# The order of ScalarE's work in a fused attention loop: evictions, the two parts of the rates, keys scaled by halves

### What is the reference?

```python
q = (rmsnorm_2(c_q, q_norm_g) @ w_uq).reshape(B, S, N_HEADS, QK_DIM)
kv = (rmsnorm_2(c_kv, kv_norm_g) @ w_ukv).reshape(B, S, N_HEADS, QK_NOPE + V_DIM)
k_nope, v = kv[..., :QK_NOPE], kv[..., QK_NOPE:]
k = jnp.concatenate([k_nope, k_pe_h], axis=-1)
q = rmsnorm_2(q, qk_q_g)
k = rmsnorm_2(k, qk_k_g)
...
for s0 in range(0, S, Q_BLOCK):
    e = s0 + Q_BLOCK
    s = jnp.einsum("bqhd,bkhd->bhqk", q[:, s0:e], k[:, :e]).astype(jnp.float32) * scale
    mask = jnp.arange(e)[None, :] <= (s0 + jnp.arange(Q_BLOCK))[:, None]
    p = jax.nn.softmax(jnp.where(mask, s, -jnp.inf), axis=-1).astype(v.dtype)
    outs.append(jnp.einsum("bhqk,bkhd->bqhd", p, v[:, :e]))
```

### What was edited?

ScalarE's step is reordered. In step 7 it empties the first half of the next key before the exponent instead of at the end of the step; the first halves of the rotary part and of the query, and the values of a step's first place, are emptied before the copies of the transposed rates instead of behind them. The function that computed logarithm and exponent in step 4, ahead of the copies, becomes two: the logarithms at the end of step 4, the exponents in step 5. VectorE scales own and shared keys together, by halves of 512 tokens, the first half in step 6, the second in step 7 (before: own keys in step 5, shared keys in step 6, each in one piece); the query's scales move from step 5 to step 6. TensorE waits for the second half of the keys only ahead of the scores of block 4.

```diff
--- before.py
+++ after.py
@@ -2481,17 +2481,14 @@
                 st.settle()
                 tt(qrot[:, p % 2, :], qrot[:, p % 2, :], qs[:, :], ALU.add).then_inc(rotated, 1)
 
-            def scale_keys(g):
-                u = g % 2
+            def scale_keys(g, f):
+                u, rows = g % 2, slice(64 * (g % 2), 64 * (g % 2) + 64)
                 dve.wait_ge(roots_ready, 2 * g + 1)
                 dve.wait_ge(k_evicted, 2 * g + 2)
-                st(tt(k_g[:, u, :], k_g[:, u, :], k_sq[:, :], ALU.mult))
-
-            def scale_shared(g):
-                u, rows = g % 2, slice(64 * (g % 2), 64 * (g % 2) + 64)
+                st(tt(k_g[:, u, fs(f)], k_g[:, u, fs(f)], k_sq[:, fs(f)], ALU.mult))
                 if g >= 2:
                     dve.wait_ge(score_ready, NQ * (g - 1))
-                st(tt(k_r[rows, u, :], krot[rows, :], k_sq[rows, :], ALU.mult))
+                st(tt(k_r[rows, u, fs(f)], krot[rows, fs(f)], k_sq[rows, fs(f)], ALU.mult))
                 st.settle()
                 dve.sem_inc(k_ready, 1)
 
@@ -2556,9 +2553,9 @@
             dve.wait_ge(kv_root_ready, 1)
             dve.wait_ge(krot_loaded, 16)
             st.link(tt(krot[:, :], krot[:, :], kv_root, ALU.mult))
-            scale_keys(0)
-            scale_shared(0)
             query_scales(0)
+            for f in range(2):
+                scale_keys(0, f)
             low_weights(1)
             low_values(1)
             for n, (h, b) in enumerate(every):
@@ -2581,14 +2578,15 @@
                 if b == 4 and g % 2 == 0:
                     rotate_sin(g // 2)
                 if b == 5:
-                    scale_keys(g)
-                    query_scales(g)
                     if g % 2 == 0:
                         rotate_sum(g // 2)
                 if b == 6:
-                    scale_shared(g)
+                    scale_keys(g, 0)
+                    query_scales(g)
                     if g + 1 < H:
                         low_weights(g + 1)
+                if b == 7:
+                    scale_keys(g, 1)
             normalise(*every[-1])
             for last in every[-3:]:
                 outputs(*last)
@@ -2623,7 +2621,7 @@
             def take_key(g, f):
                 act.wait_ge(k_made, 2 * g + f + 1)
                 if g:
-                    act.wait_ge(k_ready, g)
+                    act.wait_ge(k_ready, 2 * g - 1 + f)
                 if g >= 2:
                     act.wait_ge(score_ready, NQ * (g - 1))
                 nc.scalar.activation(k_sq[:, fs(f)], k_bank(g, f), ACT.Square).then_inc(k_squared, 1)
@@ -2644,11 +2642,13 @@
                 nc.scalar.activation(v_tok[:, 4 * i:4 * i + 4, t * P:(t + 1) * P], v_bank(j).rearrange("p (h d) -> p h d", h=4), ACT.Copy,
                                      scale=kv_inv[:, t:t + 1]).then_inc(v_copied, 1)
 
-            def roots(g):
+            def logarithms(g):
                 act.wait_ge(s_read, 2 * g + 2)
                 nc.scalar.activation(k_sq[:, :], k_sq[:, :], ACT.Ln).then_inc(logs_ready, 1)
                 act.wait_ge(mean_ready, g + 1)
                 nc.scalar.activation(q_root[:, :], q_mean[:, :], ACT.Ln).then_inc(logs_ready, 1)
+
+            def rates(g):
                 act.wait_ge(logs_ready, 2 * g + 2)
                 nc.scalar.activation(k_sq[:, :], k_sq[:, :], ACT.Exp, scale=-0.5).then_inc(roots_ready, 1)
                 if g:
@@ -2698,7 +2698,8 @@
                 evict_values(j)
             act.wait_ge(key_mean_ready, 1)
             nc.scalar.activation(kv_root, kv_mean, ACT.Sqrt).then_inc(kv_root_ready, 1)
-            roots(0)
+            logarithms(0)
+            rates(0)
             for j in range(NQ // 2, NQ):
                 evict_values(j)
             high_weights(1)
@@ -2706,6 +2707,8 @@
             take_key(1, 0)
             for n, (h, b) in enumerate(every):
                 g = h + 1
+                if b == 7 and g + 1 < H:
+                    take_key(g + 1, 0)
                 probs(h, b)
                 if b == 0 and g < H:
                     take_key(g, 1)
@@ -2713,26 +2716,26 @@
                     take_rotary(g // 2, 1)
                 if b == 2 and g < H:
                     take_query(g, 1)
-                if b == 4 and g < H:
-                    roots(g)
                 if b and (h, b - 1, 1) in late_v:
                     evict_values(late_v[h, b - 1, 1])
-                if n >= 1:
-                    copies(*every[n - 1])
+                if b == 5 and g < H:
+                    rates(g)
                 if b == 0 and g < H and g % 2 == 0:
                     take_rotary(g // 2, 0)
                 if b == 1 and g < H:
                     take_query(g, 0)
+                if (h, b, 0) in late_v:
+                    evict_values(late_v[h, b, 0])
+                if n >= 1:
+                    copies(*every[n - 1])
+                if b == 4 and g < H:
+                    logarithms(g)
                 if b == 5 and g + 1 < H:
                     high_weights(g + 1)
-                if b == 7 and g + 1 < H:
-                    take_key(g + 1, 0)
                 if g == H and 2 <= b < 6:
                     m = b - 2
                     act.wait_ge(ahead_loaded[m], 16)
                     nc.scalar.copy(to_split[m][2], to_split[m][1]).then_inc(ahead_hi, 1)
-                if (h, b, 0) in late_v:
-                    evict_values(late_v[h, b, 0])
             copies(*every[-1])
 
         @block.tensor
@@ -2816,8 +2819,9 @@
             def scores(h, b):
                 n = NQ * h + b
                 u, hu = n % 2, h % 2
+                if b % 4 == 0:
+                    pe.wait_ge(k_ready, 2 * h + 1 + b // 4)
                 if b == 0:
-                    pe.wait_ge(k_ready, h + 1)
                     pe.wait_ge(q_evicted, 2 * h + 2)
                     pe.wait_ge(rotated, h // 2 + 1)
                 if n >= 2:
```

### What does the profiler show before the change?

One profiled execution on the slowest core, in us unless ns is written; L12 is line 12 of the kernel. 1 busy time (PEld: TensorE's weight loads), 2 busy tenths in 40 slices (PEclk: granted clock), 3 DMA queues, 4 the chain that ended last, 5 costly groups with the idle time before them and its releaser, 6 DMA issues. The chain is left out here.

```text
span 3390.2 us, 46544 instructions
## 1 busy us (share of the span) xinstructions
PE 3089.7 (91%) x19662; PEld 2275.2 (67%) x19662; DVE 1530.9 (45%) x2256; ACT 993.1 (29%) x1447; POOL 266.2 (8%) x347
## 2 busy tenths in 40 slices
PE   8999789988999999999999998888889978888886
PEld 6778568877788888887787785666678753333333
DVE  5657344454566346654544454445543442111113
ACT  5333233232223222332433324444532211000000
POOL 0221012121000000000000000000001001111111
PEclk9999799999999999999999999999999998989898
DMA  3332341214333443344222223000154458999998
GB/s 128 118 131 97 127 135 48 58 34 163 101 100 94 135 132 95 98 124 146 97 75 75 81 87 109 18 27 22 38 204 166 174 210 330 423 423 424 423 387 348
DMA packets 140695, 526.06 MB, mean 155 GB/s; under 512 B 19681, under 2 KB 52129, under 8 KB 121417
## 3 DMA queue, kind: packets, MB, share of 16 engines
q1 hardware_dynamic: 102304, 411.06, 33.1%
q0 software_dynamic: 33056, 100.73, 8.0%
q10 hardware_dynamic: 5128, 11.30, 0.9%
HBM read 450.51 MB, written 90.34 MB: 160 GB/s over the span
## 5 line engine op out<-in xcount | busy, mean ns | idle before, releaser
L1388 ACT CAST have_w_hi<-have_w_raw 128x1024 fp32r<-128x1024 f32 (+1 forms) x144 | 148.0, 1028 | 478.7 <-PE ff_acc L55 475.9
L53 PE MATMUL ff_acc<-have_x_hi,have_w_hi 128*128 128x512 f32 x704 | 274.6, 390 | 2.0 <-DVE have_w_lo L1526 2.0
L55 PE MATMUL ff_acc<-have_x_hi,have_w_lo 128*128 128x512 f32 x704 | 273.9, 389 | 0.0
L54 PE MATMUL ff_acc<-have_x_lo,have_w_hi 128*128 128x512 f32 x704 | 273.9, 389 | 0.0
L1526 DVE TENSOR_TENSOR have_w_lo<-have_w_raw,have_w_hi 128x1024 fp32r<-128x1024 f32 (+1 forms) x144 | 171.9, 1194 | 149.5 <-ACT have_w_hi L1388 148.6
L53 PE MATMUL in_acc<-in_x_hi,in_w_hi 128*128 128x512 f32 x432 | 174.8, 405 | 16.6 <-DVE in_x_lo L1210 14.6
L55 PE MATMUL in_acc<-in_x_hi,in_w_lo 128*128 128x512 f32 x432 | 169.3, 392 | 0.0
L54 PE MATMUL in_acc<-in_x_lo,in_w_hi 128*128 128x512 f32 x432 | 169.2, 392 | 0.0
L3597 DVE TENSOR_TENSOR ex_h<-ex_ap,ex_s 128x256 f32<-128x256 f32 x34 | 14.4, 425 | 337.0 <-ACT ex_s L3563 337.0
L53 PE MATMUL ff_acc<-ff_rest,have_w_hi 128*128 128x512 f32 x416 | 164.5, 395 | 0.0
L55 PE MATMUL ff_acc<-ff_rest,have_w_lo 128*128 128x512 f32 x416 | 164.1, 394 | 0.0
(11 more groups left out here) (665 smaller groups left out, 6514.7 us busy)
## 6 DMA issues: line engine op xcount, KB each, us to landing
wide_b_lo<-in_w SPq DMA_DIRECT2D x24, 2048.0 KB, 39.9
wide_a_lo<-in_ew SPq DMA_DIRECT2D x48, 1024.0 KB, 38.2
wide_a_hi<-in_w SPq DMA_DIRECT2D x24, 2048.0 KB, 35.8
have_w_raw<-in_w_up SPq DMA_DIRECT2D x88, 512.0 KB, 3.5
wide_b_hi<-in_w SPq DMA_DIRECT2D x20, 2048.0 KB, 36.4
wide_w<-in_ew SPq DMA_DIRECT2D x20, 1024.0 KB, 38.2
have_w_raw<-in_w_in SPq DMA_DIRECT2D x37, 512.0 KB, 3.5
have_w_raw<-in_w_down SPq DMA_DIRECT2D x32, 512.0 KB, 3.6
```

Of the source, the lines that this page charges most:

```text
L53: pe.matmul(out, w_hi, x_hi, start=first, stop=False)
L54: pe.matmul(out, w_hi, x_lo, start=False, stop=False)
L55: return pe.matmul(out, w_lo, x_hi, start=False, stop=last)
L1388: nc.scalar.copy(w_hi[:, j % 3, 0:width], w_raw[:, j % 2, 0:width]).then_inc(w_hi_done, 1)
```

### What were the times without the change?

| | |
|---|---|
| time, median of 3 runs | 3397.4 us (3393.28 to 3397.7) |
| profiled execution, its own time | 3391.99 us |
| its span | 3390.2 us |
| mean granted TensorE clock over the span | 0.961 |
| PE (TensorE matmul) busy | 3089.7 us (91%) |
| DVE (VectorE) busy | 1530.9 us (45%) |
| ACT (ScalarE) busy | 993.1 us (29%) |
| attention loop, 2100 to 2470 us: PE / DVE / ACT busy | 320.62 / 179.45 / 181.35 of 370 us |

### What did the forecast say?

It took TensorE's waits for ScalarE in the attention loop (33.2 us) as what counts. Key 10, values 6, copies 5, less 4 for new waits, plus 3 for clock: 20 us, so 3377 us, range 3360 to 3391.

### Faster or slower?

The edit saved 1.0% of the run time.

The changed kernel takes 3368.28 us (median of 6 runs, 3362.28 to 3373.72) against 3396.13 us (median of 6, 3391.67 to 3406.83) for the kernel before: ratio 0.9895, 95% interval 0.9862 to 0.9928. The difference of the medians is 27.9 us.

The account below looks back on a forecast made before the run.

Parts of the forecast that it names:

- the clock: Attention loop: some stalls also cost granted clock, 0.91 in one stretch; fewer stalls should give 2 to 4 us, 3 summed.
- The values: Attention loop: value eviction no longer stands behind the logarithm and exponent block; 6 of TensorE's 10.9 us wait should go.
- The copies: Attention loop: copies of transposed rates no longer stand behind the logarithm and exponent block; 5 of 7.9 us should go.
- The key: Step 7: key's first half emptied ahead of the exponent; 10 of TensorE's 14.4 us wait for the key bank should go.
- New waits: Attention loop: 4 us taken back for new waits, such as from a later exponent of step 7.
- The exponent of step 7: Step 7: starts later by one eviction at most, about 1.3 us (twice 0.71 us), with slack behind it.
- The way to the other side: ScalarE waits at unfilled banks, later work slips; 0.2 us in 64 steps eats the gain, 0.5 gives 3409; slower 0.06.

### Why was the prediction right in direction and short in size?

The main cause of the gain: in the kernel before, ScalarE computed the next head's rates in one block of 4.9 us (two table loads, two long activations) in step 4, and the eviction of a value bank that was already full stood behind it. That holds for the first two heads, the only ones with values in step 3: TensorE stood still for 4.78 us in the first and 5.15 us in the second, and its clock fell to the lower level behind both. With the whole change but this block back in its old place, the loop took 360.5 us; with the block in that same place and only the waiting value eviction ahead of it, 345.8 us. So 14.7 us hang on that one order (9.7 us of value wait, 4.7 us of slower matmuls, 0.3 us of others), of the 28.5 us that the change saved in the loop. The second cause is the key bank's eviction ahead of the exponent of step 7: with it alone undone the loop was 9.4 us longer.

Point by point:

- The prediction took TensorE's waits for ScalarE as what counts in the loop, and said that ScalarE was not full but stood in the wrong place. That was right: its busy time hardly changed (181.35 us before, 180.38 us after), while TensorE's idle time fell by 20.2 us.
- It forecast 20 us, 3377 us in a range of 3360 to 3391; measured were 27.9 us between the medians and 3368.28 us. The direction and the range held. TensorE's idle time came nearer than its terms did: 17 us were forecast and 20.2 us measured, because 3.2 us too many at the key stood against 3.7 and 2.9 us too few at values and copies. That closeness is luck.
- The term that was mis-sized most is the clock: 3 us were forecast, 8.3 us measured, as the shorter sum of the same 1635 matmul records. The prediction read the clock's loss from a single stretch at 0.91, and those 46 us alone fall short of the full clock by about 4 us (an estimate: 46 times 0.09). The loop before has four dips behind waits, behind the value waits of 4.78 and 5.15 us and behind two of the key waits of about 2.15 us; the longest, behind the 5.15 us, averaged 0.59 over 8 us. The changed kernel has one, 0.57 over 4 us, behind a wait of 2.21 us of the scores in the last head.
- The values were put at 6 us of 10.9 us; 9.7 us went. The copies were put at 5 us of 7.9 us; all 7.9 us went.
- The key was put at 10 us of 14.4 us; 6.8 us went. The first half's six waits of about 2.1 us vanished, but TensorE now comes earlier to the key's second half, which is still emptied behind the exponent of step 0: its wait, 0.40 us at most before, is 1.5 to 1.8 us in four heads. The prediction took no account of that half.
- New waits were put at 4 us; the size came out, the place did not. The exponent of step 7 was named (later by twice 0.71 us, which is 1.4 and not the 1.3 us that it gave), and no new wait of the scores for it is seen. What grew is the scores' wait for the exponents as a whole, from 3.2 us, all of it at the last head's scores, to 7.1 us: 3.4 us there and 3.7 us in seven new waits of 0.44 to 0.62 us, one in each other head, for the exponent of step 5, which now stands behind the logarithms and a table load. With the block whole at the end of step 4 this wait was 14.0 us, so parting it there is worth about 7 us of idle time.
- The way to the other side, ScalarE standing before banks that are not full yet, did not show: with the copies put ahead of the evictions again the loop took 342.6 us against 343.6 us, within what single loops scatter. Its price was worked out wrong as well: 0.2 us in each of 64 steps is 12.8 us and would not have eaten a gain of 20 us; that takes 0.31 us.

Halves of the keys are a small term: scaled whole, the loop took 346.1 us, 1.6 us more of it idle. Taken one at a time, the undone parts (16.9, 9.4, 2.5 and -1.0 us) sum to 27.8 us of the 28.5 us, which leaves little room for overlap, though each can be off by 2 to 3 us. The move of the own keys' and the query's scaling from step 5 to step 6 was not undone by itself. What stays open is how much of the clock's 8.3 us a second execution would show: each loop was profiled once. The two dips behind the waits of about 5 us came back when the block did; behind the key waits of about 2.15 us the clock fell in two heads of six, and in two of six, not the same two, when the key's first half was put back.

### What carries over to other kernels?

In an engine that works in program order, look at what stands ahead of the release of a shared buffer, not at how busy the engine is: a block of 4.9 us that stood ahead of an eviction in two heads cost 14.7 us in a loop where ScalarE was half idle. Count the clock with the wait: a wait of 5 us on TensorE here cost about half as much again in slower matmuls. When a long block is moved behind the urgent work, part it where the next urgent instruction comes, and look where the released engine will arrive next: here part of the key's wait moved on to its second half.

### What did the runs show of the hardware?

ScalarE did not take an eviction whose bank had long been full ahead of the block that stood before it in its program (the bank was full at about 2180 us, the eviction began at 2187.24 us). The Trainium skill, page "PSUM — Partial Sum Buffer", section "Engine vs sequencer instructions", says that ScalarE's queue is strictly first in, first out, and the trace agrees.

A switch from logarithm to exponent cost its table load and hardly more. In the timeline of the changed kernel:

```profile
2228.48 0.19 ACT L2649 ACTIVATE at_q_root<-at_q_mean 128x8 f32<-128x8 f32 x1
2228.69 1.28 ACT L2664 ACT_TABLE_LOAD   x1
...
2229.98 0.99 ACT L2664 ACTIVATE at_pr<-at_score,at_bias,at_q_scale 128x768 f32<-128x768 f32 x1
```

From the end of the logarithm (2228.67) to the start of the exponent it is 1.31 us, nearly all of it the load. The Trainium skill, page "ScalarE: Activation LUTs", section "What ACT_TABLE_LOAD costs", gives about 1.28 us for the load and a drain of about 1.38 us, some 2.66 us for a switch. The load agrees; the drain is not to be seen between these instructions, and the measurement decides here.

TensorE's clock fell behind both waits of about 5 us, with matmuls of 512 columns at 0.63 us instead of 0.40 us (the levels of 1.2 and 2.4 GHz), and behind two of the six key waits of about 2.15 us at step 7, not behind the other four. With the key's eviction put back to the end of step 7 in the changed kernel the six waits were there again, with dips behind two of them, not in the same two heads. In the loops of the eight profiled kernels no dip began behind a wait of less than 2 us.
